# Stick-breaking heads two at a time, cross-attention keys' first half in fp32, and the fourth scan in another place

### What is the reference?

```
proj = rms_norm(h) @ w_in              # u | retention q,k,v,g | stick-breaking q,k,v
y_a  = s5_mixer(u)                     # complex diagonal scan over time
y_b  = retention_mixer(q, k, v, g)     # 4 heads of 64, rotary, decay, group norm
# stick-breaking, 8 heads of 64, mask: key < query
z        = q @ k.T
log_fail = where(mask, log_sigmoid(-z), 0)
after    = reverse_cumsum(log_fail) - log_fail
y_c      = where(mask, exp(log_sigmoid(z) + after), 0) @ v
h += concat[rms_norm(y_a), y_b, rms_norm(y_c)] @ w_out
h += cross_attention(rms_norm(h), rms_norm(mem))   # k, v = rms_norm(mem) @ w_kv
h += swiglu(rms_norm(h))               # layer one; layer two: top-2-of-8 experts
```

### What does the change do?

The eight stick-breaking heads go two at a time: scores of a pair stand in two neighbouring banks, and each pass of ScalarE and VectorE covers 768 columns. `sa` and `slf` hold one pair, `sw` two. The state output and the retention transposes (`heads_rest`, otherwise as before) stand between the last pair's sums and its output product. The first half of the keys is computed in fp32 straight from the ring, in four parts placed before and between the pairs; its weights are not split any more, and its ring slots come free when the second part is done. The rest of mem is subtracted inside the heads. In layer one the fourth scan follows the rotary. x and mem load in halves, six weight blocks instead of two go ahead of mem, and the constants and the small state tensors come behind the ring's first blocks; ScalarE takes half of the first scaled transposes. In the dense feed-forward VectorE subtracts two blocks at once. The selection matrices of the experts are transposed by an fp32r product with the identity.

```diff
-FILLERS = {0: 1, 2: 2, 4: 3}
-SPLIT_IN_HEADS = {1: 3, 3: 4, 4: 5, 6: 6}
+FILLERS = {0: (0, 1), 2: (1, 0), 3: (1, 1)}
+SP = SH // 2
 PAIRS = 3
-K0, OUT0, V0, Q0, V1, O0, SPLITS = 0, 8, 16, 20, 28, 32, 40
+K1, OUT0, V0, Q0, V1, O0, SPLITS = 0, 4, 12, 16, 24, 28, 36
...
-        use(2, "kT", l, 0)
-        use(1, "kT", l, 1)
+        use(1, "kT", l, 0)
         use(7, "ro", l)
...
+        for q in range(SP + 1):
+            if q < SP:
+                use(2 + 2 * (q % 2), "sz", l, q)
+            if q:
+                use(2 + 2 * ((q - 1) % 2), "sc", l, q - 1)
+            if q < RH // 2:
+                use(0, "rs", l, 2 * q)
+                use(0, "rs", l, 2 * q + 1)
+            if q in FILLERS and FILLERS[q][1] == 0:
+                use(1, "kT", l, FILLERS[q][0])
+            if q % 2 == 1:
+                use(6 + q // 2, "so", l, q // 2)
+        use(1, "ybT", l)
+        use(0, "y", l)
+        turn[0] = 2
...
-    items = [(float(i), "block", i) for i in range(len(blocks))]
+    items = [(float(i), "block", i) for i in range(len(blocks))] if engine == "scalar" else \
+        [(i + 1.0, "block", i) for i in range(0, len(blocks), 2)]
...
-        sa = zone_s[:, 3072:3840].rearrange("p (b s) -> p b s", b=2)
-        slf = xT[:, 0:3, :].rearrange("p c s -> p (c s)").rearrange("p (b s) -> p b s", b=2)
-        sw = xT[:, :, :].rearrange("p c s -> p (c s)")[:, 768:1920].rearrange("p (b s) -> p b s", b=3)
+        sa = zone_s[:, 3072:3840].rearrange("p (x s) -> p x s", x=2)
+        slf = xT[:, 0:3, :].rearrange("p c s -> p (c s)").rearrange("p (x s) -> p x s", x=2)
+        sw = [x.rearrange("p c s -> p (c s)").rearrange("p (x s) -> p x s", x=2) for x in (yT[:, 0:3, :], xT[:, 3:6, :])]
...
-        attn_jobs = [k for k in jobs if k[0] in ("kv", "out", "q", "o")]
+        attn_jobs = [k for k in jobs if k[0] in ("out", "q", "o") or k[0] == "kv" and k[2]]
...
-                return ye_lo[:, 0, :], ye_lo[:, 1, :]
+                return tuple(x[:, :, :, :].rearrange("p b k s -> p (b k s)") for x in (h_hi, h_lo))
...
-            sync.dma_start(h[:, :, :], a["x"][0].rearrange("(t p) d -> p t d", p=P)).then_inc(x_in, 16)
+            for t in range(TT):
+                sync.dma_start(h[:, t, :], a["x"][0, t * P:(t + 1) * P, :]).then_inc(x_in[t], 16)
             sync.dma_start(consts[:, FIRST], a["consts"][:, FIRST]).then_inc(consts_in, 16)
             for n, r in (("mix_norm_w", "mix_norm"), ("cross_norm_w", "cross_norm"), ("ffn_norm_w", "ffn_norm"),
                          ("mix_out_gain", "gain"), ("ssm_d", "ssm_d")):
             sync.dma_start(rows_in[ROW["mem_norm", 0]:ROW["mem_norm", 0] + 8, :],
                           a["mem_norm_w"].rearrange("(r p) -> r p", p=P)).then_inc(rows_landed, 16)
             sync.dma_start(rows_in[ROWS:P, :], a["consts"][0:P - ROWS, 0:P]).then_inc(rows_landed, 16)
-            for n in range(2):
+            for n in range(6):
                 start_load(sync, n, source(jobs[n]))
...
+            for t in range(TT):
+                sync.dma_start(memT[:, 4 * t:4 * t + 4, :].rearrange("p c s -> p (c s)"),
+                               a["mem"][0, t * P:(t + 1) * P, :]).then_inc(mem_in[t], 16)
...
+            for n in range(6, SLOTS):
+                start_load(sync, n, source(jobs[n]))
+            sync.dma_start(consts[:, FIRST.stop:], a["consts"][:, FIRST.stop:]).then_inc(consts_rest_in, 16)
+            sync.dma_start(consts[:, 0:FIRST.start], a["consts"][:, 0:FIRST.start]).then_inc(consts_rest_in, 16)
...
-            sync.wait_ge(rows_landed, 16 * N_ROW_LOADS)
-            for t in range(TT):
-                sync.dma_start(memT[:, 4 * t:4 * t + 4, :].rearrange("p c s -> p (c s)"),
-                               a["mem"][0, t * P:(t + 1) * P, :]).then_inc(mem_in, 16)
-            for n in range(2, SLOTS):
-                start_load(sync, n, source(jobs[n]))
-                if n == 5:
-                    sync.dma_start(consts[:, FIRST.stop:], a["consts"][:, FIRST.stop:]).then_inc(consts_rest_in, 16)
-                    sync.dma_start(consts[:, 0:FIRST.start], a["consts"][:, 0:FIRST.start]).then_inc(consts_rest_in, 16)
...
+            def key_part(l, i, ccs):
+
+                cols_part(("kT", l, i), i, memT, "kv", l, 0, ccs)
+
+            def key_block(l, kq):
+
+                split_cols("kT", "kv", l, 1, 1, kq, memT_hi, memT_lo)
...
-                    pe.wait_ge(s["mem_lo"], 2)
-                key_block(l, 0, 0)
+                    xT_written("mem", 0)
+                key_part(l, 0, (0,))
...
+                def pair_scores(q):
+
+                    claim("sz", l, q)
+                    cc = q
+                    for cols_, qs in ((slice(0, 256), slice(0, 256)), (slice(256, 384), slice(P, 256))):
+                        for x in range(2):
+                            p0, ks = DH * x, slice(P, 256) if cols_.start else slice(0, P)
+                            mm = nc.tensor.matmul(two_banks("sz", l, q)[:, x, cols_], skT[p0:p0 + DH, cc, ks], sqT[p0:p0 + DH, cc, qs],
+                                                  start=not cols_.start, stop=True, skip_group_check=True)
+                    done(mm, "sz", l, q)
+
+                def pair_sums(q):
+
+                    claim("sc", l, q)
+                    pe.wait_ge(s["slf_ready"], SP * l + q + 1)
+                    for x in range(2):
+                        bk, lf = two_banks("sc", l, q)[:, x], slf[:, x]
+                        nc.tensor.matmul(bk, c("tri_ge"), lf, start=False, stop=True, skip_group_check=True)
+                        mm = nc.tensor.matmul(bk[:, P:256], ones, lf[:, 256:384], start=False, stop=True, skip_group_check=True)
+                    done(mm, "sc", l, q)
+
+                def pair_out(q):
+
+                    so = claim("so", l, q // 2) if q % 2 == 0 else bank(("so", l, q // 2))
+                    pe.wait_ge(s["sw_ready"], SP * l + q + 1)
+                    w, o = sw[q % 2], 256 * (q % 2)
                     for t in range(TT):
-                        o = cc * 256 + t * P
-                        mm = nc.tensor.transpose(bk[:, o:o + P], ro[:, t, cc * P:(cc + 1) * P], ident)
-                done(mm, "ybT", l)
-
-                wait_taken(pe, "CT", l)
-                bk = claim("y", l)
-                for i in range(NT):
-                    if i % 2 == 0:
-                        pe.wait_ge(s["x_ready"], 4 * l + i // 2 + 1)
-                    q = 32 * (i % 4)
-                    for r in range(2):
-                        mm = nc.tensor.matmul(bk[q:q + 32, 256 * (i // 4):256 * (i // 4) + 256], CT[:, i // 4, r, q:q + 32],
-                                              zone_b[:, i, r, :], start=(r == 0), stop=(r == 1), skip_group_check=True)
-                done(mm, "y", l)
+                        for x in range(2):
+                            p0, vv = DH * x, slice(DH * (2 * q + x), DH * (2 * q + x) + DH)
+                            if t == 0:
+                                mm = nc.tensor.matmul(so[p0:p0 + DH, o:o + 256], sv[:, 0, vv], w[:, x, 0:256], start=True, stop=False,
+                                                      skip_group_check=True)
+                            else:
+                                mm = nc.tensor.matmul(so[p0:p0 + DH, o + P:o + 256], sv[:, 1, vv], w[:, x, 256:384], start=False,
+                                                      stop=True, skip_group_check=True)
+                    if q % 2:
+                        done(mm, "so", l, q // 2)
...
+                def filler(q):
+                    if q in FILLERS:
+                        i, half = FILLERS[q]
+                        key_part(l, i, (half,))
+
+                pair_scores(0)
+                ret_scores(0)
+                filler(0)
+                ret_scores(1)
+                ret_out(0)
+                pair_scores(1)
+                pair_sums(0)
+                ret_scores(2)
+                ret_out(1)
+                ret_scores(3)
+                ret_out(2)
+                filler(1)
+                pair_out(0)
+                for q in range(2, SP + 1):
+                    if q < SP:
+                        pair_scores(q)
+                    pair_sums(q - 1)
+                    if q == 2:
+                        done(ret_out(3), "ro", l)
+                    filler(q)
+                    if q == SP:
+                        heads_rest()
+                    pair_out(q - 1)
...
+                pe.wait_ge(s["mem_lo"], 2)
+                key_block(l, 0)
+                key_block(l, 1)
...
-                        mm = nc.tensor.transpose(bk[:, x * P:(x + 1) * P], sel[:, o:o + P].bitcast(F32), ident)
+                        mm = nc.tensor.matmul(bk[:, x * P:(x + 1) * P], sel[:, o:o + P], ident_r[:, :], start=(x == 0), stop=True,
+                                              skip_group_check=True)
...
+            row_norm(h, arrival=x_in)
...
+            for i in (1, 3):
```

(192 more changed lines are left out.)

22 lines of the change are left out of this document (3 added, 19 removed).

### Where does the old version spend its time?

The page is one execution under the profiler, slowest core; times in us unless marked ns, Lnnn a source line. Parts: engine busy times, 40 slices in busy tenths (PEclk is TensorE's granted clock), DMA queues, the critical chain, the costliest instruction groups (busy, mean ns, idle before and its releaser), DMA issues.

```text
span 1567.4 us, 19554 instructions
## 1 busy us (share of the span) xinstructions
PE 1496.8 (95%) x7201; PEld 1224.6 (78%) x7201; DVE 1142.6 (73%) x1205; ACT 926.6 (59%) x1329; POOL 56.7 (4%) x70
## 2 busy tenths in 40 slices
PE   7997999899999998999799999999999999999996
PEld 6665897788887667897688888888888888888885
DVE  4977554557544946554678988889888898888995
ACT  3423654544343125654567777778777777777874
POOL 0000000084000000000000000000000000000000
PEclk9997999999999999999799999999999999999999
DMA  9441453465652441543289999999999999999992
GB/s 299 163 158 43 140 168 97 151 188 188 195 182 68 164 158 42 175 148 113 83 297 381 356 392 335 330 379 359 391 333 337 372 366 384 332 339 376 365 385 80
DMA packets 201664, 384.40 MB, mean 245 GB/s; under 512 B 20443, under 2 KB 62171, under 8 KB 201563
## 3 DMA queue, kind: packets, MB, share of 16 engines
q1 hardware_dynamic: 196982, 382.38, 69.6%
q10 hardware_dynamic: 4580, 0.71, 0.3%
HBM read 381.98 MB, written 1.05 MB: 244 GB/s over the span
## 4 chain that ended last, share of the span: by engine, by line
PE 90%; DVE 4%; ACT 2%; issue 1%; SPq 1%; DMA 1%; DVEq 0%; ACTq 0%
PE ps L821 24%; PE ps L823 23%; PE ps L822 23%; PE ps L850 5%; PE ps L864 4%; PE ps L1316 1%; PE ps L1151 1%; PE ps L1132 1%; PE ps L1332 1%; PE ps L1263 1%; DVE w_lo L1848 1%; PE ps L837 1%; DMA ring<-in_w_in 1%; PE ps L1032 0%; PE ps L979 0%
## 5 line engine op out<-in xcount | busy, mean ns | idle before, releaser
L1848 DVE TENSOR_TENSOR w_lo<-ring,w_hi 128x2048 fp32r<-128x2048 f32 x264 | 590.3, 2287 | 47.8 <-ACT w_hi L1747 47.4
L1747 ACT CAST w_hi<-ring 128x1024 fp32r<-128x1024 f32 x528 | 513.4, 1057 | 2.7 <-PE ps L823 2.4
L821 PE MATMUL ps<-w_hi,x_hi 128*128 128x512 f32 x924 | 365.9, 396 | 3.9 <-DVE x_lo L1875 3.9
L823 PE MATMUL ps<-w_lo,x_hi 128*128 128x512 f32 x924 | 361.1, 391 | 0.0
L822 PE MATMUL ps<-w_hi,x_lo 128*128 128x512 f32 x880 | 343.1, 390 | 0.0
L821 PEld LDWEIGHTS ps<-w_hi,x_hi 128*128 128x128 f32 x924 | 174.3, 189 | 38.4 <-DVE x_lo L1875 4.1
L823 PEld LDWEIGHTS ps<-w_lo,x_hi 128*128 128x128 f32 x924 | 173.8, 188 | 37.3
L822 PEld LDWEIGHTS ps<-w_hi,x_lo 128*128 128x128 f32 x880 | 166.1, 189 | 32.9
L821 PE MATMUL ps<-w_hi,h_hi 128*128 128x512 f32 x440 | 171.7, 390 | 3.7 <-DVE h_lo L2394 3.7
L823 PE MATMUL ps<-w_lo,h_hi 128*128 128x512 f32 x440 | 171.4, 389 | 0.0
L822 PE MATMUL ps<-w_hi,h_lo 128*128 128x512 f32 x440 | 171.2, 389 | 0.0
(11 more groups left out here) (329 smaller groups left out, 1982.4 us busy)
## 6 DMA issues: line engine op xcount, KB each, us to landing
ring<-in_w_expert_gu SPq DMA_DIRECT2D x320, 512.0 KB, 6.0
ring<-in_w_expert_down SPq DMA_DIRECT2D x176, 512.0 KB, 6.6
ring<-in_w_in SPq DMA_DIRECT2D x44, 512.0 KB, 5.0
ring<-in_w_dense_gu SPq DMA_DIRECT2D x88, 256.0 KB, 3.4
ring<-in_w_cross_kv SPq DMA_DIRECT2D x32, 512.0 KB, 3.6
ring<-in_w_expert_gu SPq DMA_DIRECT2D x64, 256.0 KB, 5.0
ring<-in_w_dense_down SPq DMA_DIRECT2D x22, 512.0 KB, 4.7
ring<-in_w_out SPq DMA_DIRECT2D x16, 512.0 KB, 3.9
```

Of the source, the lines that this page charges most:

```text
L821: nc.tensor.matmul(dst, x, w, start=first, stop=False, skip_group_check=True)
L823: return nc.tensor.matmul(dst, x, w_rest, start=False, stop=last, skip_group_check=True)
L1747: nc.scalar.copy(w_hi[:, (p * JOBS_P + i) % STAGES_E, :], slot_of(BASE + i)).then_inc(s["hi_ready"], 1)
L1848: v.tensor_tensor(w_lo[:, st:st + 2, :], ring[:, s0:s0 + 2, :], w_hi[:, st:st + 2, :].bitcast(F32), ALU.subtract).then_inc(s["lo_ready"], 1)
```

### What were the times without the change?

| what | before |
|---|---|
| median of 3 runs | 1573.44 us (1573.3 to 1574.04) |
| profiled execution, time / span | 1569.55 / 1567.4 us |
| busy PE / DVE / ACT | 95% / 73% / 59% |
| PE busy, clock in 0 to 40 us | 28.71 us of 40, 1.00 |
| PE busy, clock in 120 to 160 us (heads, layer one) | 29.80 us of 40, 0.79 |
| PE busy, clock in 580 to 620 us (heads, layer two) | 35.73 us of 40, 1.00 |
| one pass over 128x384 in the heads, ACT / DVE | 0.49 to 0.53 / 0.56 us |
| a split key block, TensorE (105.83 to 108.87) | 3.04 us |
| one weight block split, ACT / DVE | 1.05 / 1.22 us |

### What was expected?

TensorE, 95% busy, was taken to bound the kernel. Layer one's stage minus 15, layer two's minus 4.5 and the start minus 2 gave about minus 21.5 us: 1552 us expected, range 1542 to 1561.

### Faster or slower?

The kernel now needs 1.6% less time.

| what | before | after |
|---|---|---|
| median of the timed runs | 1573.74 us | 1547.31 us |
| ratio, 95% interval | | 0.9835 [0.9818, 0.9852] |
| profiled execution, time / span | 1569.55 / 1567.4 us | 1547.46 / 1545.7 us |
| first scores to column sums, layer one | 53.7 us | 37.5 us |
| the same, layer two | 43.1 us | 37.5 us |

The profiled execution of before was 4 us faster than the runs timed beside it, so the two traces differ by 21.7 us where the medians differ by 26.4; what follows accounts for the 21.7.

The account below looks back on a forecast made before the run.

Parts of the forecast that it names:

- The stage of the heads at 38 us in both layers: First scores to column sums: TensorE's queue nearly full, 36 us plus 2 of ScalarE; layer one minus 15, layer two minus 4.5.
- The fourth scan, put behind the rotary, runs beside the last projection and leaves TensorE's path: Layer one: some 11 us of VectorE scan among the heads, the main difference between the layers, leaves TensorE's path.
- Wider passes of ScalarE and VectorE and half the handovers as layer two's gain: Heads in pairs: a 768-column pass takes about 0.9 to 1.0 us instead of twice 0.5 to 0.56; half the handovers left.
- Fp32 keys cost about 2 us a layer: Key products: 14.05 us in fp32 against four split blocks of about 3 us, so about 2 us more a layer.
- The start, 2 us: Kernel start: the second projection's wait for its weights, 1.6 us, should go; counted as minus 2 us.
- layer two's longer first key part ahead of its scores: Fp32 keys: 0.6 us of their extra cost falls ahead of the first scores, outside the 36 us.
- Wider dense subtractions, 1 us at most: Dense feed-forward: the wider subtractions, together with the expert selection, matter for 1 us at most.
- the clock did recover as forecast: Layer one's heads: the clock, 0.79 there before, should fall less once the fourth scan is gone.
- the forecast of 21.5 us: Whole kernel: layer one minus 15, layer two minus 4.5, the start minus 2, about minus 21.5 us.

### Why the forecast time held, and which steps behind it did not

The main cause of the 26 us is the stage of the stick-breaking heads: it fell to 37.5 us in both layers, from 53.7 us in layer one and 43.1 in layer two, 21.8 us together. Two things make it up. In layer one VectorE's fourth state scan no longer stands among the heads, where layer one had 5.9 us more of waits than layer two and, at a lower clock, 4.7 us more of work; with the scan alone put back the stage took 50.1 us and the kernel 12.4 us more. In both layers the products of two heads run side by side on TensorE; with the heads one at a time the stage took 44.35 us in either layer, 6.8 us more than in pairs.

**The stage of the heads at 38 us in both layers: right.** Forecast was a TensorE queue with hardly a gap; measured were 37.5 us with 3.6 us of waits, both in the tail (1.7 for the normalised retention output, 1.9 for the squares ahead of the column sums). Layer one gave 16.2 us (forecast 15), layer two 5.6 (forecast 4.5).

**The fourth scan, put behind the rotary, runs beside the last projection and leaves TensorE's path: right that it leaves it, but for a reason that was not forecast.** It needs room on VectorE. In the old kernel, with only the scan moved ahead of the heads, the time was 1572.8 us against 1572.1: five split subtractions for the keys (5.9 us) stood there already, the scan began at 100.7 us, VectorE reached the first head at 112.6 us, TensorE waited 3.9 us and then ran at half clock for 16 us. With the fp32 keys, which need no split weights, and the rest of mem subtracted among the heads (the split key products had needed it ahead of them), the scan ran from 93.4 to 105.3 us. Only its first part lay beside the last projection, which ended at 98.5, and yet TensorE did not wait for it. The same place works for heads one at a time: 44.35 us in layer one as in layer two. So in the old kernel the scan's move alone gains nothing; the fp32 keys and the later subtraction of mem together make the room. How much of it each of the two has to make was not tried.

**Wider passes of ScalarE and VectorE and half the handovers as layer two's gain: wrong.** The passes did take 0.81 to 0.84 us on ScalarE and 0.96 on VectorE, about as forecast, but with each of them cut in two the stage took 37.6 us. TensorE's queue sets this stage, not the passes. The gain is in the queue: one head's scores use half the rows of the array and its value products half the columns, and the two heads of a pair use opposite halves. Four score products take 0.85 us, as long as one head's two. With a small product over the whole array between the heads the stage took 45.9 us in layer two; 5.9 of those 8.4 us are the lost overlap and 2.5 the small products themselves. So side by side carries 5.9 of the 6.8 us that pairs are worth. The sums over keys account for another 0.8 by the chain: a pair's four products take 1.93 us, where two heads' six took 2.14, and there are four pairs. Fewer handovers show next to nothing: TensorE waited 3.6 us in pairs and 3.7 with the heads one at a time.

The Trainium skill, "TensorE: Matmul & The Clock Gate", section "Part 3: Packing small matmuls — row/col tiling", says that matmuls in distinct row groups of the array run at the same time, their starts about 4 ns apart. The trace of the changed kernel agrees in the main, with 7 ns between the starts of two heads. The same part says that matmuls start and end strictly in program order. Here the measurement differs and decides: with both products of one head queued ahead of both of the other, the four still took 0.86 us, and the other head's first product started 14 ns after the first head's first, ahead of the first head's second.

**Fp32 keys cost about 2 us a layer: right in size.** Four parts take 14.1 us on the chain (3.46 + 3.65 + 3.51 + 3.46) against four split blocks of about 3.04. With heads one at a time the net price in layer two's stage was 44.35 - 43.13 = 1.2 us, and 0.6 ahead of it.

**The start, 2 us: right.** The second projection's wait for weights is gone; the transposes of queries and keys behind the projections start at 98.54 us instead of 100.67, 2.1 us earlier, of which the longer first key part takes 0.6 back ahead of the scores. This is read from the traces; the new loads were not undone alone.

**Missed: 3.0 us at the start of the dense feed-forward.** The new bank plan also moves the banks used long after the heads. The first dense product had waited for all eight passes over the scaled transposes because it shared a bank with the last group. With the old rotation in the otherwise changed feed-forward, that wait was 3.6 us again, against 0.9.

**Missed: about 4.6 us given back outside the stages.** From layer one's column sums to layer two's first scores the changed kernel is 0.7 us shorter (415.6 against 416.3), where the 3.0 us of the dense start should show; from layer two's column sums to the end it is 2.4 us longer. Some 3.3 us of this lie in two stretches with the same products: from layer one's column sums to the feed-forward's transposes (133.1 against 131.6 us) and from layer two's column sums to the router (138.6 against 136.9). In both TensorE had a lower granted clock for a time. In the window below, with the transposes of the attention weights in layer two, the clock was 1.00 before (710 to 720 us), with the same 8.01 us busy but 41 matmul records instead of 36:

```profile
690.00:700.00 10.00, 8.01 (x36) 6.33 (x35) 3.05 (x3) 4.92 (x9) 0.00 (x0) 0.83 0.32 105
```

The column sums of layer one took 2.63 us instead of 1.99 in this execution, and 1.99 again where only the order of the heads' products differed, so such spells come and go. The same 3.6 us of waits stood ahead of layer two's column sums, which took 1.99. Why a spell falls here and not there was not tried.

**Wider dense subtractions, 1 us at most: they appear to have cost 1.8.** In the dense feed-forward VectorE took 2.29 us for two blocks, where it had taken 1.23 for one, and the low part of the last hidden block stands behind one of these passes:

```profile
PE ps L1224 <- DVE h_lo L2353: 1.0, 1, 1.0
```

The last two groups of transposes there stood 7.02 us apart instead of 5.95, and one step, in which such a pass took 4.39 us, lasted 17.51 us instead of 16.79. With the heads one at a time and the wide subtractions kept, both were the same, 7.02 and 17.51. No kernel was run without them alone, so this cause is read from the traces and not shown. Against it stands a spell of half clock that the kernel before had right behind its wait at the dense start (clock 0.50 from 298.8 to 302 us) and the changed kernel did not, some 1.6 us. Of what is left of the 4.6 us, 0.6 is layer two's longer first key part ahead of its scores, which the forecast had; about 0.5 behind the router stays unplaced.

In layer one's stage the clock did recover as forecast (0.84 over the stage before, 1.00 after). That the forecast of 21.5 us met the traces' 21.7 is in part luck: the stages and the start gave 23.3 us (16.2 + 5.6 + 1.5), and of the missed terms 3.0 us came on top and 4.6 were given back. The medians fell by 26.4 us; the 4.7 us beyond the traces are not explained by them.

### What carries over to other kernels?

Moving work off a chain paid only where the engine had room at the new place: look at what that engine does in the stretch just ahead, and what would free it, before counting the gain. Small products that use half the array's rows or columns should stand next to partners in the other half, with nothing that uses the whole array between them; their mutual order mattered little here. When a bank plan changes, follow the rotation to the end of the layer: products far behind may gain or lose a shared bank. And a pass made wider is a longer wait for whatever stands behind it on its engine.

### What did the runs show of the hardware?

Products in opposite halves of the array overlap even across kinds. Timeline of TensorE with the heads kept apart: the second head's scores (L1055) ran beside the retention scores queued behind them (L1028).

```profile
567.09 0.48 PE L1055 MATMUL ps<-zone_s 64*128 64x256 f32 x1
567.10 0.48 PE L1028 MATMUL ps<-ckv 64*128 64x256 f32 x1
```

A product of only four columns over the whole array cost 0.31 us between two heads. And a wait can cost more than itself: in the old kernel with only the scan moved, TensorE stood idle for 3.9 us up to 113.9 us, had a granted clock of 0.50, its 1.2 GHz level, from 112 to 128 us, and the stage's work took 47.4 us, against 38.9 for the same products at clock 1.00 in the old kernel's layer two. It need not: behind the 3.6 us of waits in layer two of the changed kernel the clock stayed at 1.00 (586 to 640 us).
